# Half of a table product as three rounded products, and a two-block addition on VectorE

**Trace summary.** One profiled execution on the slowest core, in us unless ns is written; L12 is line 12 of the kernel. 1 busy time (PEld: TensorE's weight loads), 2 busy tenths in 40 slices (PEclk: granted clock), 3 DMA queues, 4 the chain that ended last, 5 costly groups with the idle time before them and its releaser, 6 DMA issues. The chain is left out here.

```text
span 5369.0 us, 70429 instructions
## 1 busy us (share of the span) xinstructions
PE 5096.3 (95%) x23085; PEld 3823.6 (71%) x23085; DVE 3025.8 (56%) x3952; ACT 823.9 (15%) x1206; POOL 909.9 (17%) x760
## 2 busy tenths in 40 slices
PE   7999998999999899989967999999999999999995
PEld 5555555777777576987756777777777777777773
DVE  1465653333332111026877677777777777777776
ACT  1111111111111000121135111111111111111111
POOL 0000000000000000310000233333333333333332
PEclk8999999999999999999979999999999999999997
DMA  2211111111111223221149998889889899988997
GB/s 105 67 57 66 58 50 52 55 52 62 52 70 44 90 93 126 91 110 55 55 92 178 350 349 341 340 344 367 349 346 341 343 362 350 347 340 342 363 344 294
DMA packets 331010, 1058.89 MB, mean 197 GB/s; under 512 B 153696, under 2 KB 170464, under 8 KB 245216
## 3 DMA queue, kind: packets, MB, share of 16 engines
q0 software_dynamic: 74752, 538.99, 25.9%
q1 hardware_dynamic: 219232, 383.60, 21.8%
q10 hardware_dynamic: 36864, 134.23, 6.7%
HBM read 1002.35 MB, written 54.39 MB: 197 GB/s over the span
## 5 line engine op out<-in xcount | busy, mean ns | idle before, releaser
L1724 PE MATMUL ps<-aT,work 128*128 128x384 f32 x4096 | 1369.8, 488 | 19.8 <-DMA work<-in_v_units 14.6
L1724 PEld LDWEIGHTS ps<-aT,work 128*128 128x128 f32 x4096 | 775.3, 191 | 503.8 <-issue 31.9
L1695 PE MATMUL ps<-xhi,whi 128*128 128x384 f32 x2048 | 760.8, 371 | 0.0
L1696 PE MATMUL ps<-xlo,whi 128*128 128x384 f32 x2048 | 686.8, 335 | 0.0
L365 PE MATMUL ps<-arena 128*128 128x512 f32 x1280 | 657.5, 595 | 7.7 <-DVEq L775 7.7
L1931 DVE SCALAR_TENSOR_TENSOR keep<-work,act_w,keep 128x2048 f32<-128x2048 f32 x256 | 601.6, 2350 | 23.3 <-DMA work<-in_peer_v,cur_v 21.9
L1952 DVE CUSTOM_DVE_ANT_0 work<-work,keep 128x2048 f32<-128x2048 f32 x256 | 585.1, 2285 | 34.9 <-DMA work<-in_peer_u,cur_u 23.5
L2020 POOL DMA_INDIRECT work<-in_peer_u,cur_u x256 | 395.3, 1544 | 1191.3 <-DVE hid L1952 1183.6
L1796 ACT ACTIVATE whi<-work 128x1024 fp32r<-128x1024 f32 x240 | 253.8, 1058 | 1936.0 <-PE ps L1699 1919.6
L411 PE MATMUL ps<-arena 128*128 128x320 f32 x1920 | 535.0, 433 | 1.9 <-issue 1.3
L1902 DVE TENSOR_TENSOR wlo<-work,whi 128x1024 fp32r<-128x1024 f32 x240 | 293.6, 1223 | 370.8 <-ACT whi L1796 350.0
(11 more groups left out here) (289 smaller groups left out, 4884.7 us busy)
## 6 DMA issues: line engine op xcount, KB each, us to landing
work<-in_v_units ACTq DMA_DIRECT2D x256, 512.0 KB, 5.4
work<-in_u_units SPq DMA_DIRECT2D x240, 512.0 KB, 6.3
keep<-in_w_units SPq DMA_DIRECT2D x58, 1024.0 KB, 4.8
arena<-in_w_group SPq DMA_DIRECT2D x40, 1024.0 KB, 4.8
arena<-in_w_units SPq DMA_DIRECT2D x30, 1024.0 KB, 5.0
gates_dram<-work SPq DMA_DIRECT2D x8, 3072.0 KB, 23.9
gbuf<-gates_dram SPq DMA_DIRECT2D x124, 192.0 KB, 6.1
keep<-gates_T SPq DMA_DIRECT2D x32, 320.0 KB, 3.2
```

What stands on the lines that cost most here:

```text
L1695: pe.matmul(out, h3[:, k, :], xhi[:, 8 * half + k, :], start=half == 0 and k == 0, stop=False)
L1696: pe.matmul(out, h3[:, k, :], xlo[:, 8 * half + k, :], start=False, stop=False)
L1724: mmi = pe.matmul(out, w4[:, q, e, :], aT[:, (1 - par) * ET + e, :], start=e == 0, stop=e == ET - 1)
```

**Timings so far.**

- median of 3 runs: 5368.98 us (5368.6 to 5371.83)
- profiled execution, its own time: 5370.54 us
- its span: 5369.0 us
- mean granted TensorE clock: 0.974
- busy, of the span: PE 5096.3 us (95%), PEld 3823.6 (71%), DVE 3025.8 (56%), ACT 823.9 (15%), POOL 909.9 (17%)
- matmuls of line 1724 (second table): x4096, 1369.8 us booked busy
- matmuls of lines 1695, 1696, 1699 (first table): x2048 each, 760.8, 686.8 and 396.1 us booked busy
- from HBM: 1002.35 MB read

**Task.**

```python
def peer(xn, w_q, sub_keys, u, v):
    ...                                   # idx: (n, 8, 16) chosen experts, gate: their softmax weights
    def block(args):
        xb, ib, gb = args
        hid = jnp.einsum('pd,phkd->phk', xb, u[ib])
        act = jax.nn.gelu(hid) * gb
        return jnp.einsum('phk,phkd->pd', act, v[ib])
    out = lax.map(block, (xp, ip, gp)).reshape(-1, d)[:n]
    ...
```

**Modification.** Of the four expert tiles of a chunk the first two (`WHOLE`) keep the plain float32 product. For the other two (`SPLIT`) both operands are split: ScalarE rounds the second-table unit (`vhi`) and the activations (`ahi`), VectorE takes the rests (`vlo`, `alo`), and TensorE does three rounded products in place of one plain one. Two new waits stand on TensorE: for `vlo_done` before the rounded products of a step's first block, and `a_done` now comes for tiles 2 and 3 when `alo` is written. VectorE adds the two output blocks of a step in one operation of 2 x 384 columns instead of two of 384. `alo` and `vlo` lie in memory that earlier stages have given free.

```diff
@@ -67,6 +67,8 @@
 GT = TILES - DT
 ET = 4
 CHUNKS = NK // ET
+SPLIT = 2
+WHOLE = ET - SPLIT
 UNIT = 8 * P
 NU = 2 * ET
 GRP = SLOTS * GT // CHUNKS
@@ -97,6 +99,9 @@
             return first_sems[-1]
 
 
+        with ExitStack() as later:
+            later.enter_context(nc.sbuf_tensor("first_const", [P, P], F32))
+            alo = later.enter_context(nc.sbuf_tensor("alo", [P, 2 * SPLIT, TD], F32R))
         cst = ctx.enter_context(nc.sbuf_tensor("cst", [P, NCONST, P], F32))
         par = ctx.enter_context(nc.sbuf_tensor("par", [P, PW], F32))
 
@@ -1051,6 +1056,8 @@
             n = a.shape[1] // 4
             return a[:, k * n:(k + 1) * n, :]
 
+        with ExitStack() as later:
+            vlo = later.enter_context(nc.sbuf_tensor("vlo", [P, 2, 2 * SPLIT * P], F32R))
         sel = ctx.enter_context(nc.sbuf_tensor("sel", [P, SELW], F32))
         st = Stage("d")
         MN, EN, QN = KD, 2 * NOC, HP
@@ -1496,7 +1503,8 @@
 
 
         whi, wlo = sb2("whi", [P, 2, UNIT], F32R), sb2("wlo", [P, 2, UNIT], F32R)
-        aT = sb2("aT", [P, 2 * ET, TD])
+        aT = sb2("aT", [P, 2 * WHOLE, TD])
+        ahi, vhi = sb2("ahi", [P, 2 * SPLIT, TD], F32R), sb2("vhi", [P, 2, 2 * SPLIT * P], F32R)
 
         rows2 = keep[:, 2 * KD * TD:2 * KD * TD + 2 * GT * D]
         x1g = rows2[:, 0:GT * D].rearrange("p (t d) -> p t d", t=GT)
@@ -1553,6 +1561,7 @@
         un_ld, vn_ld, gt_ld = ([sem2(f"{n}{i}") for i in range(2)] for n in ("un_ld", "vn_ld", "gt_ld"))
         hi_done, lo_done, unit_free, v_mm = (sem2(n) for n in ("hi_done", "lo_done", "unit_free", "v_mm"))
         gelu_done, a_done, v_add, zeroed = (sem2(n) for n in ("gelu_done", "a_done", "v_add", "zeroed"))
+        a_mul, a_hi, vhi_done, vlo_done = (sem2(n) for n in ("a_mul", "a_hi", "vhi_done", "vlo_done"))
         idx_u, idx_v, ggelu, gcoef, u_used, v_used = (sem2(n) for n in ("idx_u", "idx_v", "ggelu", "gcoef", "u_used", "v_used"))
         u_ld = [sem2(f"u_ld{i}") for i in range(2)]
         v_ld = [sem2(f"v_ld{i}") for i in range(2)]
@@ -1718,10 +1727,20 @@
                         d = 2 * j + q
                         out = ps[1 + (d % 4) // 2][:, (d % 2) * 512:(d % 2) * 512 + TD]
                         wait_count(pe, "pe", v_add, c * KD + (d + 1 - KD))
-                        for e in range(ET):
+                        for e in range(WHOLE):
                             if d == 0:
                                 wait_count(pe, "pe", a_done, c * ET + (e + 3 - ET))
-                            mmi = pe.matmul(out, w4[:, q, e, :], aT[:, (1 - par) * ET + e, :], start=e == 0, stop=e == ET - 1)
+                            pe.matmul(out, w4[:, q, e, :], aT[:, (1 - par) * WHOLE + e, :], start=e == 0, stop=False)
+                        if q == 0:
+                            wait_count(pe, "pe", vlo_done, c * NU + (j + 1 - NU))
+                        for e in range(SPLIT):
+                            if d == 0:
+                                wait_count(pe, "pe", a_done, c * ET + (WHOLE + e + 3 - ET))
+                            vh, vl = (w[:, j % 2, (q * SPLIT + e) * P:(q * SPLIT + e + 1) * P] for w in (vhi, vlo))
+                            at_e = (1 - par) * SPLIT + e
+                            pe.matmul(out, vh, ahi[:, at_e, :], start=False, stop=False)
+                            pe.matmul(out, vh, alo[:, at_e, :], start=False, stop=False)
+                            mmi = pe.matmul(out, vl, ahi[:, at_e, :], start=False, stop=e == SPLIT - 1)
                         mmi.then_inc(v_mm, 1)
             phases(pe, phase)
 
@@ -1801,6 +1820,21 @@
                 wait_count(act, "act", a_done, n + 1)
                 act.activation(hbuf[:, r, :], ps[0][:, r * 512:r * 512 + TD], ACT.Gelu_apprx_tanh).then_inc(gelu_done, 1)
 
+            for e in range(SPLIT):
+                act.wait_ge(a_mul, SPLIT)
+                act.activation(ahi[:, e, :], aT[:, WHOLE + e, :], ACT.Copy).then_inc(a_hi, 1)
+
+            def high_v(n, r, ld):
+
+                wait_count(act, "act", vn_ld[r], ld)
+                raw = vraw[r].rearrange("p (d e c) -> p d e c", d=2, e=ET)[:, :, WHOLE:, :]
+                act.activation(vhi[:, r, :].rearrange("p (d e c) -> p d e c", d=2, e=SPLIT), raw, ACT.Copy).then_inc(vhi_done, 1)
+
+            def high_a(n, r, slot):
+
+                wait_count(act, "act", a_mul, n + 1)
+                act.activation(ahi[:, slot, :], hbuf[:, r, :], ACT.Copy).then_inc(a_hi, 1)
+
             def gather_gelu(c):
 
                 wait_count(act, "act", u_used, c * GRP + (2 - GRP))
@@ -1822,6 +1856,11 @@
                         gelu_tile(c * ET + (j // 2 - 1), (j // 2 + 1) % 2)
                     if j == 0 and vt is not None:
                         gather_gelu(c)
+                    if j == 0 and not first:
+                        high_a(c * SPLIT - 1, 1, (1 - par) * SPLIT + 1)
+                    if j == NU - 1 and has_u:
+                        high_a(c * SPLIT, 0, par * SPLIT)
+                    high_v(c * NU + (j - NU), j % 2, c * (8 * NU) + (16 * (j // 2) + 16 - 8 * NU))
             phases(act, phase)
 
             gather_gelu(CHUNKS + 1)
@@ -1889,7 +1928,12 @@
                     early = aT[:, 0:ET, 0:HALVES * GTOK]
                     v.wait_ge(g0_ld, 16)
                     v.tensor_tensor(early, early, gbuf[:].rearrange("p a t -> p (a t)").rearrange("p (e t) -> p e t", e=ET), ALU.mult)
-            times_stage(NGG - 1).then_inc(a_done, ET)
+            times_stage(NGG - 1).then_inc(a_mul, SPLIT)
+            v.wait_ge(a_mul, SPLIT)
+            v.sem_inc(a_done, WHOLE)
+            for e in range(SPLIT):
+                v.wait_ge(a_hi, e + 1)
+                v.tensor_tensor(alo[:, e, :], aT[:, WHOLE + e, :], ahi[:, e, :].bitcast(F32), ALU.subtract).then_inc(a_done, 1)
             v.sem_inc(v_add, 4)
             v.sem_inc(u_used, 2)
             v.sem_inc(v_used, 2)
@@ -1905,17 +1949,32 @@
 
                 wait_count(v, "dve", gelu_done, n + 3)
                 wait_count(v, "dve", gt_ld[r], ld)
-                v.tensor_tensor(aT[:, slot, :], hbuf[:, r, :], gbuf[:, r, :], ALU.mult).then_inc(a_done, 1)
+                if slot is None:
+                    v.tensor_tensor(hbuf[:, r, :], hbuf[:, r, :], gbuf[:, r, :], ALU.mult).then_inc(a_mul, 1)
+                else:
+                    v.tensor_tensor(aT[:, slot, :], hbuf[:, r, :], gbuf[:, r, :], ALU.mult).then_inc(a_done, 1)
+
+            def low_a(n, r, slot):
+
+                wait_count(v, "dve", a_hi, n + 1)
+                v.tensor_tensor(alo[:, slot, :], hbuf[:, r, :], ahi[:, slot, :].bitcast(F32), ALU.subtract).then_inc(a_done, 1)
+
+            def low_v(n, r):
+
+                wait_count(v, "dve", vhi_done, n + 1)
+                raw = vraw[r].rearrange("p (d e c) -> p d e c", d=2, e=ET)[:, :, WHOLE:, :]
+                hi, lo = (w[:, r, :].rearrange("p (d e c) -> p d e c", d=2, e=SPLIT) for w in (vhi, vlo))
+                v.tensor_tensor(lo, raw, hi.bitcast(F32), ALU.subtract).then_inc(vlo_done, 1)
 
             def add(n, d, first):
 
-                wait_count(v, "dve", v_mm, n + 5)
+                wait_count(v, "dve", v_mm, n + 6)
                 wait_count(v, "dve", v_add, n + 1)
-                src = ps[1 + (d % 4) // 2][:, (d % 2) * 512:(d % 2) * 512 + TD]
+                src = ps[1 + (d % 4) // 2][:].rearrange("p (q t) -> p q t", q=2)[:, :, 0:TD]
                 if first:
-                    v.tensor_copy(accT[:, d, :], src).then_inc(v_add, 1)
+                    v.tensor_copy(accT[:, d:d + 2, :], src).then_inc(v_add, 2)
                 else:
-                    v.tensor_tensor(accT[:, d, :], accT[:, d, :], src, ALU.add).then_inc(v_add, 1)
+                    v.tensor_tensor(accT[:, d:d + 2, :], accT[:, d:d + 2, :], src, ALU.add).then_inc(v_add, 2)
 
             def gather_coef(c):
 
@@ -1939,27 +1998,30 @@
                         else:
                             low(c * NU + (j + 1), (j + 1) % 2)
                     if j == 0 and not first:
-                        gate(c * ET - 1, 1, (1 - par) * ET + ET - 1, c * (8 * ET) - 8 * ET)
+                        gate(c * ET - 1, 1, None, c * (8 * ET) - 8 * ET)
                     if j == 0 and vt is not None:
                         gather_coef(c)
                     if j and j % 2 == 0 and has_u:
                         e = j // 2 - 1
                         if e == 0:
                             wait_count(v, "dve", v_mm, c * KD + (4 - KD))
-                        gate(c * ET + e, e % 2, par * ET + e, c * (8 * ET) + (16 * (e // 2) + 16 - 8 * ET))
+                        gate(c * ET + e, e % 2, par * WHOLE + e if e < WHOLE else None, c * (8 * ET) + (16 * (e // 2) + 16 - 8 * ET))
                     wait_count(v, "dve", u_ld[j % 2], c * (8 * GRP) + (16 * (j // 2) + 16 - 8 * GRP))
                     row = urow[0 if first and j < 3 else j % 2]
                     v.tensor_tensor_reduce(out=row, in0=row, in1=xg[:, ut, :], scale=1.0, scalar=0.0, op0=ALU.mult,
```

(11 more changed lines are left out.)

**After the run.** Run time stayed within half a per cent, down by 0.2%.

| | before | after |
|---|---|---|
| median | 5369.1 us (20 runs, 5364.89 to 5374.45) | 5359.78 us (20 runs, 5349.69 to 5368.39) |
| ratio | | 0.998, interval 0.9974 to 0.9986 |
| profiled span | 5369.0 us | 5363.3 us |
| granted clock, mean | 0.974 | 0.969 |

What follows compares the result with a forecast made beforehand. TensorE, busy 499.97 of 500 us, was taken to bound the last 2400 us. 5369 - 122 (240 shorter steps) + 4 (VectorE's additions at the end) + 2 (transfer waits) = 5253 us, range 5236 to 5298 us.

Steps and rivals of the forecast that it cites:

- TensorE's step sets the time, and goes from 9.32 to 8.81 us: Last 2400 us: TensorE never rests, so its step sets the time; four plain matmuls becoming 12 rounded save 0.51 us.
- The 240 steps: Of 256 steps, those that also hold first-table work and are bound by TensorE; at 0.51 us each, 122 us gained.
- VectorE's work rises from 6.9 to 7.6 us of a step, so it has room: VectorE per step: late low half adds 0.68 us, activations' low halves 0.14, joint addition saves 0.15; 7.6 of 8.81 us.
- The low half is ready about 4 us before TensorE wants it: In a step, VectorE's low half should be ready about 4 us before TensorE wants it.
- The transfers can rise to about 368 GB/s without holding TensorE up: Transfers rise from 347 to about 368 GB/s, share 0.95; two buffers per gather, small waits at most, 2 us allowed.
- The joint addition saves about 0.15 us of VectorE: In each step, adding two output blocks in one operation saves VectorE about 0.15 us.
- The start and the end: Last eight steps and tail: TensorE busy for only 55 of 119 us, nothing gained; VectorE's additions may cost 4 us.
- The strongest way to the other side: VectorE's idle 2.4 us per step are one chain, so 0.67 us adds to 9.32; near 5530 us; slower: chance 0.05.

**Why the prediction was wrong.**

The forecast was 5253 us, 116 us faster. Measured were 5359.8 us, 9 us faster. The main cause: at the start of every chunk the low half of the second-table unit stood in VectorE's program, with the activations' low half just ahead of it, behind the addition of the old chunk's last blocks and a reduction of 2.29 us, and TensorE waited for it. Of the profiled kernel's 29 chunks between the first and the last two, 23 lost about 1.77 us each in this way (10.65 instead of 8.88 us for the first step). The other six start at the turn of VectorE's first loop and lost 46.8 us together, 36 more than plain starts. With the two low halves put ahead of the reduction the kernel took 5312.1 us; with VectorE's loops written out flat as well, 5279.9 us and TensorE pausing once, for 1.1 us, in 2050 us. That is still 27 us above the forecast: 16 for the size of TensorE's step and 13 for the first chunk are the main terms.

Point by point:

- *TensorE's step sets the time, and goes from 9.32 to 8.81 us.* Right, with a small error of size: it measured 8.88. The four plain products gave 0.44 us, not 0.51, which makes 0.07 x 240 = 17 us. The 240 steps were a miscount: 31 chunks hold work of both tables, which is 248 steps and by the forecast's own 0.51 us another 4 us of gain, so the sum would have been 5249 us.
- *VectorE's work rises from 6.9 to 7.6 us of a step, so it has room.* The numbers held: with the low halves first and no loop on VectorE it is busy for 425 of 500 us, or 7.55 of 8.88 us. The low half of the unit took 0.69 us where 0.68 was estimated, and the joint addition 0.95 us, 0.15 less than two single ones, as estimated. But that room was an average over the step, and at a chunk's start it was not there.
- *The low half is ready about 4 us before TensorE wants it.* This step failed. It holds roughly inside a chunk, where VectorE works ahead of TensorE: in the steps 2 to 8 of those 29 chunks the low half was ready 0.8 to 5.4 us before its first use, 3.3 on average. The one figure was taken over to the first step of a chunk as well, where VectorE can't work ahead: it must first add the blocks that TensorE has just finished. From there its chain is 0.95 addition, 1.22 first-table low half, 0.55 gate, 0.16 and 0.38 coefficients, 2.29 reduction, 0.55 and 0.68 low halves, 6.4 us measured with the overlaps; TensorE's is 24 x 0.173 + 4 x 0.32 = 5.4 us of work (24 rounded products and two plain ones of two passes each), and it waited 1.54 us. The average load of an engine said nothing about this.
- *Nothing was said of the loop's turn.* In the kernel before VectorE already stopped for 3.47 us at that place. It cost TensorE 0.27 us, because the last gate was wanted later and stood ahead of the reduction. The change moved what TensorE wants behind the reduction, so that a stop of 4.49 us passed through almost whole: TensorE stood for 6.12 us, its granted clock fell from 1.00 to 0.50 in that wait (0.50 in 3483 to 3489 us, the 1.2 GHz level; the wait ended at 3486.31), and the step took 16.60 us. Of the 46.8 us of the six turns 34.1 were idle time, the rest probably mostly work at the low clock. Stops of this kind stand at jumps back and nowhere else: with the first loop written out they vanished there and appeared in the second, and with both written out VectorE stopped nowhere. The jump alone is not enough, though: with nothing but the joint addition put into the kernel before, both loops stayed and VectorE stopped at neither. Instruction packets move during a stop, and in that kernel none came on their queue in 3150 to 3950 us, where the kernel before had 29. The page "Runtime: NRT & Kernel Launch" of the Trainium skill (section "Instruction fetch mechanics") says that a taken branch whose target is outside the small window of instructions held makes the sequencer fetch it first; the trace agrees, with two instruction packets in the 6 us around the stop and next to none in the loops that did not pay.
- *The transfers can rise to about 368 GB/s without holding TensorE up.* Right. With the low halves first and no loop on VectorE the kernel ran at 366 GB/s and a share of 0.93, and no wait of TensorE for a transfer stands between 3030 and 5080 us. Units landed later (a median of 5.3 before, 7.7 us there), but inside their slack; the one wait of 1.1 us for a low half went back to gathered rows for which VectorE had waited 2.8 us.
- *The joint addition saves about 0.15 us of VectorE.* Right in size, but no time came of it: alone, on the kernel before, the ratio was 0.9999 (0.9989 to 1.0008). At a chunk start it even costs 0.46 us, since it waits for both blocks; with two additions the first step took 10.19 instead of 10.65 us.
- *The start and the end.* The first chunk was expected 4 us shorter and became 8.9 us longer (91.6 after 82.7). There the low half of the first step stands behind a reduction that waits 7.9 us for gathered rows, and TensorE waits 9.5 us for it, and 1.6 and 2.2 us for those of the next two. Putting the low halves of a chunk's first step ahead did not help here (91.6 us again), since TensorE then waited 13.5 us for that of the second step. The end was allowed 4 us, and the transfers 2; the end, from the 31st chunk on, took 1.4 us more than before.
- *The strongest way to the other side: all of VectorE's added time comes on top of TensorE's step, which gives 5530 us.* It did not happen; the loss was bound to chunk starts.

The account of the profiled runs, against the prediction: 5253, plus 16 for the step's size over 232 steps, plus 87 for the chunk starts (29 x 1.77 = 51 and 36 for the turns) less 1 that the turns had cost before, plus 13 for the first chunk, less 5 at the end, gives 5363 us, the span measured (5363.3).

What stays open: what decides whether a loop pays at its turn. The two loops changed places when code ahead of them grew, both paid when each step had one addition more, and neither paid in the kernel before with one addition less per step. The loops that paid had their instructions fetched again in every turn (23 to 29 instruction packets in 745 to 800 us) and the others did not (none or one). Whether this is the length of a loop or where it lies in memory no run varied alone. Whether the transfers would hold TensorE up with still shorter steps was not tried.

**What to carry to other kernels.**

An engine's average load doesn't tell whether a new operation on it is late. Look for the step at which that engine has just waited for the bottleneck (here the bracket of 4.95 us before the addition at the chunk's end) and add up its program from there to the new result; what the bottleneck needs goes first, work that nobody waits for behind it. Look as well for stops of the engine that cost nothing yet ("issue" of 3.5 us at a loop's turn): they come due as soon as the slack behind them is used.

**What the runs showed of the hardware.**

- VectorE stops for 3.4 us on average before the change, and for up to 5.4 us in other builds, at the turn of a loop of two chunks: in some builds in the first loop only, in others in the second only, in one in both, and in one in neither. Written out flat it did not stop. Where it stopped, 23 to 29 instruction packets came in 745 to 800 us of the loop; in a loop without stops there came none or one; in the flat text 10 or 11, which cost no stop.
- Waits of 1.54 us left TensorE's granted clock at 1.00. In or just after each of the twelve waits of 3.4 to 6.6 us at the loop turns, of the changed kernel and of the one with the low halves first, it fell to 0.50: with the one of 6.12 us in 3483 to 3489 us, with one of 3.35 us in 3764.3 to 3767.6 us. The page "TensorE: Matmul & The Clock Gate" of the Trainium skill (section "What's actually happening") names 1.2 GHz as the level after idling and 2.4 GHz as the busy one; the granted clocks of 1.00 and 0.50 fit these two levels.
- Two plain float32 products of 384 columns followed by six rounded ones, twice per step, cost little at the change of kind: the step came to 8.88 us, 0.07 us above the sum of its parts, so the changes of kind can hardly hold more than that.
